# Delta rule: a minimum on the exponent in place of mask products, and a triangular inverse with 64-column products masked on eviction and PE transposes

## The chip, the cores and the metric

The kernel runs on one core of one Trainium2 chip. The metric is the device time of one execution in microseconds, the median over several runs. TensorE is called PE here, its weight loads PEld, VectorE DVE, ScalarE ACT, GpSimd POOL, and SyncE, which issues most DMAs, SP.

## What is computed

Two transformer blocks, one behind the other, on 512 tokens of width 1024. The first has a pooling mixer, latent attention and a mixture of experts; the second has a gated delta rule with 4 heads (width 128) beside sparse attention. The change touches only the delta rule. The reference cuts it into chunks of 64 tokens:

```python
gc = jnp.cumsum(g, axis=-1)
decay = jnp.exp(jnp.where(causal, gc[..., :, None] - gc[..., None, :], -jnp.inf))
kb = k * beta[..., None]
vb = v * beta[..., None]
lmat = jnp.where(strict, jnp.einsum('bhnik,bhnjk->bhnij', kb, k) * decay, 0.0)
tmat = lax.linalg.triangular_solve(lmat + eye, jnp.broadcast_to(eye, lmat.shape),
                                   left_side=True, lower=True, unit_diagonal=True)
u = jnp.einsum('bhnij,bhnjd->bhnid', tmat, vb)
w = jnp.einsum('bhnij,bhnjd->bhnid', tmat, kb * jnp.exp(gc)[..., None])
attn = jnp.einsum('bhnik,bhnjk->bhnij', q, k) * decay
```

A state of 128x128 per head is then carried from chunk to chunk. All of it is fp32. The kernel uses chunks of 128 tokens, so T = 4 chunks, and treats the HA = 4 heads of a chunk side by side in one 128x512 tile.

## The kernel before

The whole second block is one function, `second_block`. Each engine has its own instruction list, written out by hand; the lists are joined by semaphores (`wait_ge`, `then_inc`), and each engine works its list in order. The part around the change has these stages:

- Projections. The last projection tiles (line 1913) and four products that turn the bias round with the last part of the table `levels` (line 1972).
- Chunk preparation, `chunk_products(t)` for the four chunks. PE makes rows of cumulated decay and of beta by broadcast products (lines 1997 and 1998), the products k k and q k (2002, 2003; `kk_done`) and transposes of k and v (2007, 2008). DVE subtracts the column of cumulated decay and limits the difference to zero or less (2286), ACT takes the exponential (1831), POOL multiplies it with the 0/1 masks `strict` and `upper` (1696, 1697), and DVE forms LT (2293, 2294) and AT (2296). PE begins the next chunk when DVE has read its banks (`kv_chunk_ready`, behind line 2304).
- Inverse of the unit triangular matrix by doubling: 7 levels n, in each of them the 4 chunks, 28 steps i = 4 n + t. In a step POOL cuts the off-diagonal blocks of size 2^n out of LT (1709, `step_ready`), PE multiplies them with the inverse so far (2027, `cross_done`), ACT copies the product to SBUF (1843, `cross_ready`), PE multiplies it with the transposed inverse for `inverse` (2409, in `join`) and for `inverseT` (2410), and DVE subtracts both from the old values (2316, 2317). The join of step i stands in PE's list behind the first product of step i + 1. In the last level only `inverseT` is made.
- The u and w products (2040, 2041) with the finished `inverseT`, evicted by DVE (2320) and ACT (1846).
- The state recurrence and the sparse attention, in one loop, and then the output projection. `w_out` is loaded by SP, six of its eight parts behind the chunk preparation, two behind the inverse (1647).

The tile `diff` shares its place with `step_L`, and `decay_row` with `cross`. Banks 0 and 1 take the first products of a step, 2 and 3 those for `inverse`, 4 and 5 those for `inverseT`.

Of the kernel before, what the change touches and what calls it, by code (L numbers as in the profile page):

```python
# [75 lines left out]

def constants():
# [23 lines left out]
    levels = np.zeros((P, 8 * P), np.float32)  # L101
    levels[:, 7 * P:] = part + free == P - 1
    for n in range(7):
        b = 1 << n
        same = part // (2 * b) == free // (2 * b)
        put_at = same & (part % (2 * b) < b) & (free % (2 * b) >= b)
        levels[:, n * P:(n + 1) * P] = put_at
# [1416 lines left out]
def second_block(nc, a, m, out):  # L1524
# [25 lines left out]
    step_L, cross = back.take(2, HA, P), back.take(2, HA, P)  # L1550
    diff, decay_row = step_L, cross
# [8 lines left out]
    levels, w_uv = tables.take(8, P), tables.take(HB, P)  # L1560
# [32 lines left out]
    def flat(ap, h):  # L1593
        return ap[:, h].rearrange("p h n -> p (h n)")

# [6 lines left out]
    with nc.Block() as block:  # L1602

        @block.sync
        def _(sp):
# [10 lines left out]
            for n in range(2, len(GROUPS2)):  # L1616
# [17 lines left out]
                if n == 3:  # L1634

                    sp.wait_ge(sig("small_done"), 2)
                    sp.wait_ge(sig("tile_done"), 5)
                    sp.dma_start(levels, a["levels"].rearrange("p (n c) -> p n c", n=8)).then_inc(sig("levels_loaded"), 16)
                    sp.dma_start(w_uv, a["w_uv_2"][0].rearrange("h r d -> r h d")).then_inc(sig("w_uv_loaded"), 16)
# [14 lines left out]
        def _(pool):  # L1654
# [35 lines left out]

            for t in range(T):
                pool.wait_ge(sig("decay_ready"), t + 1)
                if t >= 1:
                    pool.wait_ge(sig("chunks_ready"), t)
                d = diff[:, t % 2]
                nc.gpsimd.tensor_tensor(inv.rearrange("p (h n) -> p h n", h=HA), d, repeat(strict, HA), ALU.mult).then_inc(sig("strict_ready"), 1)
                nc.gpsimd.tensor_tensor(tmp.rearrange("p (h n) -> p h n", h=HA), d, repeat(upper, HA), ALU.mult).then_inc(sig("upper_ready"), 1)

            pool.wait_ge(sig("levels_loaded"), 16)
            for n in range(7):  # L1700
                for t in range(T):
                    i = n * T + t
                    if i == 0:
                        pool.wait_ge(sig("chunks_ready"), T)
                        pool.wait_ge(sig("upper_ready"), T)
                        pool.wait_ge(sig("strict_ready"), T)
                    if i >= 2:
                        pool.wait_ge(sig("cross_done"), i - 1)
                    nc.gpsimd.tensor_tensor(step_L[:, i % 2], LT[:, t], repeat(levels[:, n, :], HA), ALU.mult).then_inc(sig("step_ready"), 1)
# [17 lines left out]
        def _(act):  # L1727
# [109 lines left out]
            for i in range(7 * T):  # L1837
                act.wait_ge(sig("cross_done"), i + 1)
                if i >= 2:
                    act.wait_ge(sig("joined"), i - 1)  # L1840
                else:
                    act.wait_ge(sig("qg_ready"), T)
                A.activation(cross[:, i % 2], bank[i % 2][:].rearrange("p (h n) -> p h n", h=HA), ACT.Copy).then_inc(sig("cross_ready"), 1)
# [44 lines left out]
        def _(pe):  # L1888
# [80 lines left out]
            for h in range(HB):  # L1969
                if h >= 2:  # L1970
                    pe.wait_ge(sig("bias_turned"), h - 1)
                M.matmul(bank[4 + h % 2][:], levels[:, 7, :], bias[:, h, :], start=True, stop=True).then_inc(sig("bias_done"), 1)
# [45 lines left out]
            for n in range(7):  # L2018
                for t in range(T):
                    i = n * T + t  # L2020
                    if i >= 2:
                        pe.wait_ge(sig("cross_ready"), i - 1)
                    pe.wait_ge(sig("step_ready"), i + 1)
                    if n:
                        pe.wait_ge(sig("inverse_step"), i - T + 1)
                    for h in range(HA):
                        ins = M.matmul(bank[i % 2][:, h * P:(h + 1) * P], step_L[:, i % 2, h, :], ident if n == 0 else inverse[:, t, h, :], start=True, stop=True, skip_group_check=True)  # L2027
                    ins.then_inc(sig("cross_done"), 1)
                    if i >= 1:
                        join(nc, pe, m, i - 1, cross, inverse, inverseT, ident)  # L2030
            join(nc, pe, m, 7 * T - 1, cross, inverse, inverseT, ident)
# [110 lines left out]
        def _(dve):  # L2142
# [132 lines left out]
            dve.wait_ge(sig("gc_ready"), 1)  # L2275
            for t in range(T):
                b0, b1 = 4 * (t % 2), 4 * (t % 2) + 1
                dve.wait_ge(sig("rows_done"), t + 1)
                if t >= 2:
                    dve.wait_ge(sig("strict_ready"), t - 1)  # L2280
                    dve.wait_ge(sig("upper_ready"), t - 1)
                last = bank[b0][:].rearrange("p (h n) -> p h n", h=HA)[:, :, P - 1]
                V.tensor_tensor(egl[:, t, :], last, gc[:, t, :], ALU.subtract)
                for h in range(HA):

                    ins = V.tensor_scalar(diff[:, t % 2, h, :], bank[b0][:, h * P:(h + 1) * P], gc[:, t, h:h + 1], 0.0, ALU.subtract, ALU.min)
# [5 lines left out]
                dve.wait_ge(sig("strict_ready"), t + 1)  # L2292
                chain.link(V.tensor_tensor(LT[:, t], heads(2), inv.rearrange("p (h n) -> p h n", h=HA), ALU.mult))
                chain.link(V.tensor_tensor(LT[:, t], LT[:, t], heads(b1), ALU.mult))
                dve.wait_ge(sig("upper_ready"), t + 1)
                V.tensor_tensor(AT[:, t], heads(3), tmp.rearrange("p (h n) -> p h n", h=HA), ALU.mult).then_inc(sig("chunks_ready"), 1)
# [9 lines left out]
            for i in range(7 * T):  # L2306
                n, t = i // T, i % T
                one = repeat(ident, HA)
                dve.wait_ge(sig("joined"), i + 1)
                prev = one if n == 0 else inverse[:, t]  # L2310
                prevT = one if n == 0 else inverseT[:, t]
                if n:
                    dve.wait_ge(sig("inverse_step"), i - T + 1)
                    dve.wait_ge(sig("inverseT_step"), i - T + 1)
                if n < 6:
                    V.tensor_tensor(inverse[:, t], prev, heads(2 + i % 2), ALU.subtract).then_inc(sig("inverse_step"), 1)
                V.tensor_tensor(inverseT[:, t], prevT, heads(4 + i % 2), ALU.subtract).then_inc(sig("inverseT_step"), 1)
# [80 lines left out]
def join(nc, pe, m, i, cross, inverse, inverseT, ident):  # L2398

    sig, bank = m["sig"], m["bank"]  # L2400
    n, t = i // T, i % T
    pe.wait_ge(sig("cross_ready"), i + 1)
    if i >= 2:
        pe.wait_ge(sig("inverseT_step"), i - 1)
    for h in range(HA):
        o = slice(h * P, (h + 1) * P)
        turned = ident if n == 0 else inverseT[:, t, h, :]
        if n < 6:
            nc.tensor.matmul(bank[2 + i % 2][:, o], turned, cross[:, i % 2, h, :], start=True, stop=True, skip_group_check=True)  # L2409
# [26 lines left out]
```

## Time and profile before

| | us |
|---|---|
| median of 3 runs | 2288.34 |
| lowest and highest | 2287.96, 2292.45 |
| span of the profiled execution | 2281.1 |

| engine | busy us | share of the span |
|---|---|---|
| PE | 1959.4 | 86% |
| PEld | 1373.5 | 60% |
| DVE | 1618.2 | 71% |
| ACT | 1178.7 | 52% |
| POOL | 539.3 | 24% |

The span runs from the first to the last instruction of one profiled execution; the timed runs take some microseconds more. A busy time of PE counts each matmul from its start to its modelled end, and neighbours overlap, so the distance between starts is the better price of one. The clock of PE has two levels, 2.4 GHz (shown as 1.00, or 9 in the page's tenths) and 1.2 GHz (0.50). In the rows, "x8" says that eight instructions are merged, and a bracket says how long the engine stood idle before and what ended that.

### The profile page before, as it was taken

The numbers are of one execution on the slowest core, as the hardware profiler recorded it, in microseconds if no ns is written. First come the engines' busy times: TensorE is split into PE (matmuls) and PEld (weight loads), VectorE is DVE, ScalarE is ACT, GpSimd is POOL, SyncE is SP. The second block draws the span as 40 slices with busy tenths as digits, with TensorE's granted clock in tenths as the row PEclk, the third lists the DMA queues.
The fourth block names the chain that finished last, engine by engine and source line by source line (L and its number), as shares of the span: only waits on it lengthen the run. The fifth ranks groups of instructions, "written<-read, shape, count | busy, mean of one in ns | idle before, by whom it ended". The sixth has DMA issues, their size and how long they took to land. (4 is left out here: it accounts for less than half of the span.)

```text
span 2281.1 us, 25545 instructions
## 1 busy us (share of the span) xinstructions
PE 1959.4 (86%) x8197; PEld 1373.5 (60%) x8198; DVE 1618.2 (71%) x1781; ACT 1178.7 (52%) x1188; POOL 539.3 (24%) x234
## 2 busy tenths in 40 slices
PE   6978839999898998999989989899839979969678
PEld 3355437677676776777767767667614434469543
DVE  3174578888988889888888888888850666644452
ACT  3333237666676676766766667667512453212230
POOL 0030012423324233232242332322350000024100
PEclk9988859999999999999999999999959799979789
DMA  5104447999999999999999999999872011010000
GB/s 166 74 10 157 177 143 263 321 335 331 321 343 323 336 337 320 339 321 329 340 323 338 333 316 341 318 329 341 306 246 68 11 65 37 0 56 1 19 1 37
DMA packets 215696, 500.39 MB, mean 219 GB/s; under 512 B 24657, under 2 KB 26942, under 8 KB 214530
## 3 DMA queue, kind: packets, MB, share of 16 engines
q1 hardware_dynamic: 208450, 473.59, 59.3%
q0 software_dynamic: 7200, 26.22, 3.2%
q8 instruction: 25, 0.41, 0.1%
q14 instruction: 21, 0.17, 0.0%
HBM read 478.76 MB, written 20.98 MB: 219 GB/s over the span
## 5 line engine op out<-in xcount | busy, mean ns | idle before, releaser
L1045 DVE TENSOR_TENSOR part<-ring,part 128x2048 fp32r<-128x2048 f32 x316 | 804.7, 2562 | 160.0 <-ACT part L1119 159.7
L1119 ACT ACTIVATE part<-ring 128x2048 fp32r<-128x2048 f32 x380 | 726.2, 1914 | 317.8 <-DMA ring<-in_w_gate_up 176.4
L1045 POOL TENSOR_TENSOR part<-ring,part 128x2048 fp32r<-128x2048 f32 x64 | 377.3, 5896 | 890.9 <-ACT part L1119 890.6
L1213 PE MATMUL bank<-part,xT_hi 128*128 128x512 f32 x1024 | 423.8, 414 | 1.6 <-issue 1.6
L1214 PE MATMUL bank<-part,xT_hi 128*128 128x512 f32 x1024 | 405.3, 396 | 0.0
L1216 PE MATMUL bank<-part,xT_lo 128*128 128x512 f32 x1024 | 322.0, 395 | 0.0
L1213 PEld LDWEIGHTS bank<-part,xT_hi 128*128 128x128 f32 x1024 | 193.1, 189 | 50.7 <-issue 2.0
L1216 PEld LDWEIGHTS bank<-part,xT_lo 128*128 128x128 f32 x1024 | 192.9, 188 | 47.2
L1213 PE MATMUL bank<-part,actT_hi 128*128 128x512 f32 x512 | 218.6, 427 | 0.4
L1214 PEld LDWEIGHTS bank<-part,xT_hi 128*128 128x128 f32 x1024 | 193.2, 189 | 41.6
L1214 PE MATMUL bank<-part,actT_hi 128*128 128x512 f32 x512 | 208.4, 407 | 0.0
L1913 PE MATMUL bank<-ring 128*128 128x512 f32 x448 | 198.0, 602 | 0.2 <-ACT rest L1805 0.2
L1216 PE MATMUL bank<-part,actT_lo 128*128 128x512 f32 x512 | 164.1, 402 | 0.0
L1913 PEld LDWEIGHTS bank<-ring 128*128 128x128 f32 x448 | 86.8, 194 | 112.3 <-issue 111.0
L1303 DVE SCALAR_TENSOR_TENSOR rest<-rest 128x512 f32<-128x512 f32 x64 | 124.5, 1945 | 2.2
L1213 PEld LDWEIGHTS bank<-part,actT_hi 128*128 128x128 f32 x512 | 100.8, 197 | 34.2 <-issue 13.8
L1196 PE MATMUL bank<-rest 128*128 128x128 f32 x264 | 41.7, 309 | 85.5 <-DVE actT_lo L1316 73.3
L1216 PEld LDWEIGHTS bank<-part,actT_lo 128*128 128x128 f32 x512 | 98.9, 193 | 24.5
L1214 PEld LDWEIGHTS bank<-part,actT_hi 128*128 128x128 f32 x512 | 100.6, 197 | 20.1
L1196 PEld LDWEIGHTS bank<-rest 128*128 128x128 f32 x264 | 32.6, 156 | 99.4 <-issue 87.1
L1133 ACT ACTIVATE rest<-rest 128x512 f32<-128x512 f32 x64 | 40.5, 632 | 98.8 <-DVE rest L1297 98.8
L1202 PE MATMUL bank<-rest 128*128 128x128 f32 x256 | 40.2, 280 | 38.6 <-DVE xT_lo L1312 38.2
(428 smaller groups left out, 2470.6 us busy)
## 6 DMA issues: line engine op xcount, KB each, us to landing
ring<-in_w_gate_up SPq DMA_DIRECT2D x512, 512.0 KB, 6.5
ring<-in_w_down SPq DMA_DIRECT2D x256, 512.0 KB, 5.6
expert_rows<-rest SPq DMA_DIRECT2D x32, 512.0 KB, 6.5
ring<-in_w_in SPq DMA_DIRECT2D x7, 2048.0 KB, 7.9
rest<-in_w_ada SPq DMA_DIRECT2D x8, 1536.0 KB, 6.6
ring<-in_w_out SPq DMA_DIRECT2D x16, 512.0 KB, 5.5
ring<-in_w_in SPq DMA_DIRECT2D x8, 464.0 KB, 6.9
rest<-in_x SPq DMA_DIRECT2D x4, 512.0 KB, 5.7
```

The costliest lines, as they stand in the source:

```text
L1045: (nc.gpsimd if pool else nc.vector).tensor_tensor(lo[c % PARTS], raw(c), hi[c % PARTS].bitcast(F32), ALU.subtract).then_inc(sig("pool_lo_ ...
L1119: nc.scalar.activation(hi[c % PARTS], raw(c), ACT.Copy).then_inc(sig("hi_ready"), 1)
L1133: nc.scalar.activation(sigm[:, h, :], gate[:, h, :], ACT.Sigmoid, scale=ALPHA).then_inc(sig(f"sigm_ready{h}"), 1)
L1196: ins = nc.tensor.transpose(bank[5 - h][:, k * P:(k + 1) * P], xg[:, (4 * h + k) * P:(4 * h + k + 1) * P], ident)
L1202: ins = nc.tensor.transpose(bank[4 + h][:, k * P:(k + 1) * P], act_[:, h, k * P:(k + 1) * P], ident)
L1213: nc.tensor.matmul(outs[g], rows_hi[:, n, :], w_hi[:, k, g, :], start=(first and k == 0), stop=False, skip_group_check=True)
L1214: nc.tensor.matmul(outs[g], rows_hi[:, n, :], w_lo[:, k, g, :], start=False, stop=False, skip_group_check=True)
L1216: ins = nc.tensor.matmul(outs[g], rows_lo[:, n, :], w_hi[:, k, g, :], start=False, stop=(last and k == 1), skip_group_check=True)
L1303: V.scalar_tensor_tensor(out=up[:, h, :], in0=up[:, h, :], scalar=1.0, in1=gate[:, h, :], op0=ALU.add, op1=ALU.mult).then_inc(gated, 1)
L1913: ins = M.matmul(bank[i % 2][0:n, :], w[:, k, c0:c0 + n], hT[:, k, :], start=(k == 0), stop=(k == KT - 1))
```

## The change

The constant `levels` keeps, per level, only 64 columns (the columns of the first halves of the blocks), and gains a table `upper_min`, 0 on and above the diagonal and -1e30 below it. The subtraction of the exponent takes the minimum with that table, so that the exponential is 0 where it has to be, and POOL's two mask products per chunk go. LT is no longer strict; its unwanted entries are masked later. In the inverse PE multiplies the whole LT with the first-half columns of `inverse` (64 columns, strided), DVE masks that product when it takes it from the bank (`mask`), PE multiplies the transposed inverse with these 64 columns (`join`, left out in level 0), and DVE subtracts the result from the first-half columns of `inverse` in place (`step`). The transposed inverse is no longer multiplied out: PE transposes `inverse` after each step (`turn_inverse`) and ACT copies it out. POOL only writes four identities at the start. The diff, cut to its core:

```diff
-    levels = np.zeros((P, 8 * P), np.float32)
+    levels = np.zeros((P, LEVELS), np.float32)
+    levels[:, 7 * HALF:7 * HALF + P] = part + free == P - 1
+    levels[:, 7 * HALF + P:] = np.where(part <= free, 0.0, NEG)
     for n in range(7):
         b = 1 << n
+        first = p[p % (2 * b) < b]
+        same = part // (2 * b) == first[None, :] // (2 * b)
+        levels[:, n * HALF:(n + 1) * HALF] = same & (part % (2 * b) >= b)
...
-    step_L, cross = back.take(2, HA, P), back.take(2, HA, P)
-    diff, decay_row = step_L, cross
+    diff, decay_row = back.take(2, HA, P), back.take(2, HA, P)
+    cross = diff
...
 POOL
-            for t in range(T):
-                pool.wait_ge(sig("decay_ready"), t + 1)
...
-                nc.gpsimd.tensor_tensor(inv..., d, repeat(strict, HA), ALU.mult).then_inc(sig("strict_ready"), 1)
-                nc.gpsimd.tensor_tensor(tmp..., d, repeat(upper, HA), ALU.mult).then_inc(sig("upper_ready"), 1)
-            for n in range(7):
...
-                    nc.gpsimd.tensor_tensor(step_L[:, i % 2], LT[:, t], repeat(levels[:, n, :], HA), ALU.mult).then_inc(sig("step_ready"), 1)
+            pool.wait_ge(sig("tile_done"), 29)
+            for t in range(T):
+                nc.gpsimd.tensor_copy(inverse[:, t], repeat(ident, HA)).then_inc(sig("inverse_begun"), 1)
 ACT
             for i in range(7 * T):
-                act.wait_ge(sig("cross_done"), i + 1)
...
-                A.activation(cross[:, i % 2], bank[i % 2]..., ACT.Copy).then_inc(sig("cross_ready"), 1)
+                act.wait_ge(sig("inverse_turned"), i + 1)
+                A.activation(inverseT[:, i % T], heads(4 + i % 2), ACT.Copy).then_inc(sig("inverseT_step"), 1)
 PE
+            def below(i):
+                n, t = i // T, i % T
+                if i >= 2:
+                    pe.wait_ge(sig("cross_ready"), i - 1)
+                if n:
+                    pe.wait_ge(sig("inverse_step"), i - T + 1)
+                for h in range(HA):
+                    ins = M.matmul(bank[i % 2][:, h * HALF:(h + 1) * HALF], LT[:, t, h, :], firsts(ident if n == 0 else inverse[:, t, h, :], n), start=True, stop=True, skip_group_check=True)
+                ins.then_inc(sig("cross_done"), 1)
+            def join(i):
+                t = i % T
+                pe.wait_ge(sig("cross_ready"), i + 1)
+                pe.wait_ge(sig("inverseT_step"), i - T + 1)
+                if i >= T + 2:
+                    pe.wait_ge(sig("inverse_step"), i - 1)
+                for h in range(HA):
+                    ins = M.matmul(bank[2 + i % 2][:, h * HALF:(h + 1) * HALF], inverseT[:, t, h, :], cross[:, i % 2, h, 0:HALF], start=True, stop=True, skip_group_check=True)
+                ins.then_inc(sig("joined"), 1)
+            def turn_inverse(i):
+                t = i % T
+                pe.wait_ge(sig("inverse_step"), i + 1)
+                if i >= 2:
+                    pe.wait_ge(sig("inverseT_step"), i - 1)
+                for h in range(HA):
+                    ins = M.transpose(bank[4 + i % 2][:, h * P:(h + 1) * P], inverse[:, t, h, :], ident)
+                ins.then_inc(sig("inverse_turned"), 1)
+            for i in range(7 * T + 2):
+                if i < 7 * T:
+                    below(i)
+                if T <= i - 1 < 7 * T:
+                    join(i - 1)
+                if 0 <= i - 2:
+                    turn_inverse(i - 2)
 DVE, chunk preparation
+            dve.wait_ge(sig("levels_loaded"), 16)
...
-                    ins = V.tensor_scalar(diff[:, t % 2, h, :], bank[b0][...], gc[:, t, h:h + 1], 0.0, ALU.subtract, ALU.min)
+                    ins = V.scalar_tensor_tensor(out=diff[:, t % 2, h, :], in0=bank[b0][...], scalar=gc[:, t, h:h + 1], in1=upper_min, op0=ALU.subtract, op1=ALU.min)
...
-                dve.wait_ge(sig("strict_ready"), t + 1)
-                chain.link(V.tensor_tensor(LT[:, t], heads(2), inv..., ALU.mult))
-                chain.link(V.tensor_tensor(LT[:, t], LT[:, t], heads(b1), ALU.mult))
-                dve.wait_ge(sig("upper_ready"), t + 1)
-                V.tensor_tensor(AT[:, t], heads(3), tmp..., ALU.mult).then_inc(sig("chunks_ready"), 1)
+                dve.wait_ge(sig("decay_ready"), t + 1)
+                chain.link(V.tensor_tensor(LT[:, t], heads(2), diff[:, t % 2], ALU.mult))
+                V.tensor_tensor(AT[:, t], heads(3), diff[:, t % 2], ALU.mult)
+                V.tensor_tensor(LT[:, t], LT[:, t], heads(b1), ALU.mult).then_inc(sig("chunks_ready"), 1)
 DVE, inverse
+            def mask(i):
+                n = i // T
+                dve.wait_ge(sig("cross_done"), i + 1)
...
+                V.tensor_tensor(cross[:, i % 2, :, 0:HALF], bank[i % 2][:, 0:HA * HALF]..., m_n, ALU.mult).then_inc(sig("cross_ready"), 1)
+            def step(i):
+                n, t = i // T, i % T
+                old = firsts_of_heads(inverse[:, t], n)
...
+                V.tensor_tensor(old, old, change, ALU.subtract).then_inc(sig("inverse_step"), 1)
+            for i in range(7 * T + 1):
+                if i < 7 * T:
+                    mask(i)
+                if i:
+                    step(i - 1)
```

## Rows read from the trace of the kernel before

**Rows 1.** The page, part 2: granted PE clock in 40 slices, in tenths.

```profile
PEclk9988859999999999999999999999959799979789
```

**Rows 2.** Windows: us; busy PE, PEld, DVE, ACT, POOL (records); clock; DMA; GB/s.

```profile
1993.00:2040.40 47.40, 25.34 (x161) 24.54 (x161) 24.08 (x54) 5.89 (x14) 12.45 (x10) 0.81 0.01 3
2040.40:2115.50 75.10, 74.37 (x640) 74.18 (x640) 33.59 (x52) 16.73 (x28) 29.28 (x29) 0.96 0.11 41
2115.50:2123.70 8.20, 7.46 (x65) 7.28 (x65) 2.77 (x4) 2.39 (x4) 0.00 (x0) 1.00 0.35 128
```

**Rows 3.** Chain of waits, inverse (start, us, what); last row, PE's timeline behind it.

```profile
2054.86 0.89 PE bank L2027 x8
2057.54 0.89 PE bank L2027 x8
...
2115.55 0.49 PE L2040 MATMUL bank<-ring 128*128 128x128 f32 x2 [0.78 <-DVE ring L2317]
```

**Rows 4.** Timeline, chunk preparation: start, us, engine, line, operation, tiles, shape [idle before].

```profile
1997.86 1.14 DVE L2290 TENSOR_TENSOR rest<-rest 128x16 f32<-128x16 f32 x1 [1.38 <-ACT rest L1835]
...
2007.72 1.12 DVE L2286 TENSOR_SCALAR ring<-bank,rest 128x128 f32<-128x128 f32 x4
...
2009.37 0.62 ACT L1831 ACTIVATE ring<-ring 128x512 f32<-128x512 f32 x1
...
2010.07 1.27 POOL L1696 TENSOR_TENSOR rest<-ring,rest 128x512 f32<-128x512 f32 x1 [9.88 <-ACT ring L1831]
...
2011.29 1.27 POOL L1697 TENSOR_TENSOR rest<-ring,rest 128x512 f32<-128x512 f32 x1
2011.44 0.69 DVE L2293 TENSOR_TENSOR ring<-bank,rest 128x512 f32<-128x512 f32 x1 [2.60 <-POOL rest L1696]
...
2012.89 0.69 DVE L2296 TENSOR_TENSOR ring<-bank,rest 128x512 f32<-128x512 f32 x1
2013.50 0.16 DVE L2298 COPY rest<-ring 128x4 f32<-128x4 f32 x1
...
2040.37 3.75 PE L2027 MATMUL bank<-rest,ring 128*128 128x128 f32 x16 [5.61 <-DVE ring L2304]
```

**Rows 5.** Timeline, PE, attention of the first block; line 621 transposes, line 630 64 columns.

```profile
173.17 0.85 PE L621 MATMUL bank<-rest 128*128 128x128 f32 x3
173.81 1.38 PE L630 MATMUL bank<-rest 128*128 128x64 f32 x6
174.98 2.02 PE L613 MATMUL bank<-ring 96*128 96x512 f32 x2
...
179.86 0.60 PE L621 MATMUL bank<-rest 128*128 128x128 f32 x4
180.30 1.00 PE L630 MATMUL bank<-rest 128*128 128x64 f32 x8
181.14 1.08 PE L613 MATMUL bank<-ring 96*128 96x512 f32 x2
```

**Rows 6.** Windows again: inverse, attention (170, 180), router (288), transposes (1709.5), behind them.

```profile
2040.40:2045.90 5.50, 5.50 (x26) 5.50 (x27) 0.00 (x0) 1.19 (x2) 2.25 (x3) 0.50 0.90 316
...
170.00:175.00 5.00, 5.00 (x19) 3.78 (x19) 2.29 (x6) 1.34 (x4) 0.00 (x0) 0.50 0.01 3
180.00:185.00 5.00, 5.00 (x38) 3.86 (x36) 3.38 (x8) 1.56 (x4) 0.00 (x0) 1.00 0.00 0
288.00:298.00 10.00, 10.00 (x50) 10.00 (x49) 9.93 (x6) 5.48 (x4) 0.00 (x0) 0.50 0.43 132
...
1709.50:1718.00 8.50, 5.18 (x18) 3.37 (x19) 2.51 (x4) 2.77 (x4) 3.45 (x6) 0.50 0.06 18
1718.00:1721.00 3.00, 2.66 (x17) 1.60 (x16) 0.00 (x0) 2.71 (x5) 0.00 (x0) 0.96 0.00 0
```

**Rows 7.** Timeline, DVE: a 128x256 and four 128x128 three-operand instructions from a bank.

```profile
2132.42 0.43 DVE L2354 SCALAR_TENSOR_TENSOR rest<-bank,rest 128x256 f32<-128x256 f32 x1 [1.85 <-PE bank L2051]
...
2159.06 1.12 DVE L2338 SCALAR_TENSOR_TENSOR ring<-ring,rest,bank 128x128 f32<-128x128 f32 x4 [5.29 <-PE bank L2091]
```

More of the change, by code:

```diff
@@ L74 @@
 NCON = _at
+HALF = P // 2
+LEVELS = 7 * HALF + 2 * P
 def constants():
@@ L1559, in second_block @@
     tables = Place(rest, keep.at - KT * 208, keep.at)
-    levels, w_uv = tables.take(8, P), tables.take(HB, P)
+    levels, w_uv = tables.take(LEVELS), tables.take(HB, P)
+    turned_round, upper_min = levels[:, 7 * HALF:7 * HALF + P], levels[:, 7 * HALF + P:LEVELS]
     z_a, z_b = keep.take(HA, S), keep.take(HB, S)
@@ L1594, in flat, with firsts, firsts_of_heads, packed @@
         return ap[:, h].rearrange("p h n -> p (h n)")
+    def firsts(ap, n):
+        return ap.rearrange("p (m two b) -> p m two b", two=2, b=1 << n)[:, :, 0, :]
+    def firsts_of_heads(ap, n):
+        return ap.rearrange("p h (m two b) -> p h m two b", two=2, b=1 << n)[:, :, :, 0, :]
+    def packed(ap, n):
+        return ap.rearrange("p (h m b) -> p h m b", h=HA, b=1 << n)
     def delta_chunk(i, step):
@@ L1637, in _ @@
                     sp.wait_ge(sig("tile_done"), 5)
-                    sp.dma_start(levels, a["levels"].rearrange("p (n c) -> p n c", n=8)).then_inc(sig("levels_loaded"), 16)
+                    sp.dma_start(levels, a["levels"]).then_inc(sig("levels_loaded"), 16)
                     sp.dma_start(w_uv, a["w_uv_2"][0].rearrange("h r d -> r h d")).then_inc(sig("w_uv_loaded"), 16)
@@ L1971, in _ @@
                     pe.wait_ge(sig("bias_turned"), h - 1)
-                M.matmul(bank[4 + h % 2][:], levels[:, 7, :], bias[:, h, :], start=True, stop=True).then_inc(sig("bias_done"), 1)
+                M.matmul(bank[4 + h % 2][:], turned_round, bias[:, h, :], start=True, stop=True).then_inc(sig("bias_done"), 1)
             pe.wait_ge(sig("g_ready"), 1)
@@ L2017, in _ @@
             pe.wait_ge(sig("decay_row_ready"), T)
[L2018 to L2030, printed above, removed]
@@ L2284, in _ @@
                 for h in range(HA):
-                    ins = V.tensor_scalar(diff[:, t % 2, h, :], bank[b0][:, h * P:(h + 1) * P], gc[:, t, h:h + 1], 0.0, ALU.subtract, ALU.min)
+                    ins = V.scalar_tensor_tensor(out=diff[:, t % 2, h, :], in0=bank[b0][:, h * P:(h + 1) * P], scalar=gc[:, t, h:h + 1], in1=upper_min, op0=ALU.subtract, op1=ALU.min)
                 ins.then_inc(sig("diff_ready"), 1)
@@ L2395, in _ @@
                 ins.then_inc(sig("x_out"), 1)
[L2398 to L2409, printed above, removed]
-        ins = nc.tensor.matmul(bank[4 + i % 2][:, o], cross[:, i % 2, h, :], turned, start=True, stop=True, skip_group_check=True)
-    ins.then_inc(sig("joined"), 1)
 INPUTS = ["x", "positions", "g_attn_norm", "w_in", "w_pool", "b_pool", "pool_scale", "g_q_a", "w_q_b", "g_kv_a",
```

51 lines of the change are left out of this document (13 added, 38 removed).

## The prediction

> **What bounds the kernel now.** Read first the page's clock line [rows 1]: TensorE (PE) is at its high level almost everywhere except near the end. The change touches three stretches there, so the next view is the busy time of each engine by stretch [rows 2]: the chunk preparation (1993 to 2040.4 us), the inverse (2040.4 to 2115.5) and the u and w products (2115.5 to 2123.7). In the inverse PE is busy 74.37 of 75.10 us with 640 matmul records, while DVE has 33.59, ACT 16.73 and POOL 29.28: PE alone sets its length, and the 28 masked copies of POOL lie beside it. An fp32 product is two records, an fp32 transpose one. The chain of waits [rows 3] gives the pace: 2057.54 - 2054.86 = 2.68 us from one step to the next, for 24 records (8 of line 2027 in 0.89 us, 8 each of lines 2409 and 2410), 0.1117 us per record.
>
> In the chunk preparation PE is busy only 25.34 of 47.40 us. The timeline of one chunk [rows 4] shows a chain through the other engines: four subtractions on DVE, two exponentials on ACT (the second at 2009.37), POOL's `strict` product at 2010.07 for 1.27 us, and only then line 2293 at 2011.44. The three stretches are on the path that sets the end; what follows them is not edited.
>
> **Chunk preparation.** Removed: the POOL products. ACT's exponential ends at 2009.37 + 0.62 = 2009.99; POOL followed 0.08 us behind it, so DVE can. Instead of 2011.44 its first product starts near 2010.07: 1.37 us saved. The three DVE products took 2013.50 - 2011.44 = 2.06 us, the first two, with a chained wait behind each, 0.725 apiece (to 2012.89), the third 0.61; the new order waits once, 0.725 + 0.61 + 0.61 = 1.94, 0.12 saved. The subtractions become a three-operand form: four such took 1.12 us [rows 7], the four old ones also 1.12 [rows 4], no cost. In the first chunk, line 2290, a 128x16 product, took 1.14 us while POOL worked beside it [rows 4]; if POOL held it up, about 1.0 us is gained there, if not nothing. Sum: 3 x 1.49 + 0.12 + (0 to 1.0) = 4.6 to 5.6. What is late next is `kk_done`: DVE's first product also waits for the 16 records behind the row products, and at the low clock these take 16 x 0.213 = 3.4 us [rows 5], against 2010.07 - 2007.72 = 2.35 us that DVE and ACT then need. That can give back up to 1.1 us in two or three chunks. I take 5 saved, bounds 2 to 6.
>
> **POOL and the waits.** The four identity copies that POOL now makes cost about 4 x 1.27 us by its nearest row, behind the last projection tile and some 40 us before level 0 needs them: hidden. They could hold up a DVE instruction as above, 0 to 1.2 us; I take 0, since line 2293 took only its 0.69 us at 2011.44 while POOL's second product (2011.29) ran beside it. DVE's new wait for `levels_loaded` comes after PE's wait for the same load in front of line 1972: nothing. Behind the `mask` wait stands the subtraction of the step before, whose product PE issues later than the one waited for: nothing. The two late `w_out` loads wait for the inverse's end, and only the last stage reads them.
>
> **The inverse: records.** Per step the change issues 4 products of 64 columns (8 records), from level 1 on 4 more (8 records), and 4 transposes (4 records): 12 and 20 records for 24, or 4 x 12 + 24 x 20 = 528 for 640. The question is what a record of 64 columns costs. The first block has them [rows 5]: line 630 multiplies a full 128x128 fp32 operand by 64 columns. At the high level eight of them take 181.14 - 180.30 = 0.84 us, about what eight 128-column records take (0.89); the four transposes in front take 0.44. At the low level six take 174.98 - 173.81 = 1.17 us and three transposes 0.64, 0.213 each. So halving the columns saves almost nothing: only the first record behind transposes is short. At the high level a step is 0.84 + 0.89 + 0.44 = 2.17 us (level 0: 1.28), at the low one (1.17 + 0.43) + 1.71 + 0.85 = 4.16 us (level 0: 2.45).
>
> DVE does two 128x256 products per step, 0.43 us each [rows 7], ACT one 128x512 copy of about 0.62 us: 0.9 and 0.6 us under 2.17. The strided operands have no row. If their stride doubled DVE's time (1.7) it would still lie under PE; if it doubled the 64 columns for PE, the record would be like a 128-column one, which has the same interval. Cost 0.
>
> At the end a chain is added: the last subtraction, four transposes, an ACT copy, 0.43 + 0.85 + 0.62 and some 0.5 of handoffs (an estimate) = 2.4 us at the low level and 2.0 at the high; PE waited 0.78 there [rows 3].
>
> **The inverse: which clock.** This decides the sign. The granted clock by stretch [rows 6] shows: the inverse starts at 0.50, behind a pause of PE of 5.61 us [rows 4]; it stays there for about 5.5 us of back-to-back 128-column products and then has 1.00. After the change the pause is 5.6 - 1.5 = 4.1 us or a little less, and I take it to start low again. What then runs is products with half the columns in the same interval. Two stretches are near. At 288 to 298 PE works without a pause (10.00 of 10.00 us) on 32-column products of the router, and the clock has fallen to 0.50 and stays. At 170 to 175, attention with 64-column products, transposes and, richer than here, 512-column scores, PE is busy 5.00 of 5.00 and stands at 0.50; it comes back to 1.00 only later [rows 5, 6]. The new mix lies between them, and closer to the second only in level 0, where a third of the records are transposes. Against it: the same attention mix holds 1.00 once it has it (180 to 185), so a stage that got up would stay up. I take the low level for the whole inverse.
>
> Transposes do bring the clock up: at 1709.5 to 1718 PE does nothing but transposes, at 0.50, and 1718 to 1721 then has 0.96 [rows 6]. The Trainium skill (TensorE: Matmul & The Clock Gate, Part 4: PE-mode transpose) says the opposite, that the gate does not count them as PE work. By its rule nothing but the thin products would be left to raise the clock and the forecast below would be surer; by the row a rise in level 0 stays possible, and that is why I leave it a chance.
>
> Low: 4 x 2.45 + 24 x 4.16 = 109.6, + 2.4 = 112.0 us. From 2040.37 to 2115.55 it was 75.2 [rows 2, 3]: +36.8. The u and w products, 7.46 us busy at 1.00, then start low: 0 to +7 (all at the low level); I take +2, as the old inverse lost about half of 5.5 us when it started low.
>
> **Sum.** -5 + 36.8 + 2 = +33.8. The profiled span is 2281.1 us, the median of the timed runs 2288.34, 7.2 us lie around it and stay: span 2281.1 + 33.8 = 2314.9, time 2288.3 + 33.8 = 2322. Own range: 29 to 38 from the bounds of the chunks and the late start, with 4 us for the next stage's clock: 2311 to 2331.
>
> **Rivals.**
> Warm. The inverse reaches 1.00 soon, as the old one did, or starts with it because the gap is shorter. 4 x 1.28 + 24 x 2.17 = 57.2, + 2.7 for a start at the low level, + 2.0 = 62, 13 less than 75.2; with the chunks -18: 2270, faster. For it: PE never waits, and 180 to 185 holds 1.00 on 64-column work. Against: 288 to 298. The point from which it decides is the first steps, level 0 above all. The Trainium skill (same page, Why this matters for your kernels) ties the high level to uninterrupted matmuls and the low one to idle gaps; by that rule this rival is what happens, 2270. The busy row at 288 to 298 does not agree.
> Partly. It rises on the way. Each step at the high level is 2.0 us shorter; risen after half of the steps, 2322 - 28 = 2294. 2275 to 2311.
> Thin products pay. A 64-column record here costs half a 128-column one, 0.056 or 0.107 us. Step 1.34 or 2.6 us: 2249 at the high level, 2280 at the low. Rows 5 speak against it at both levels; it is the case in which the change does what its columns say.
>
> **How the numbers follow.** Low 0.75, partly 0.08, warm 0.14, thin products 0.03. Predicted 2322. The low case's own range holds about 0.72; to leave out no more than 0.2 the range takes in the partly case: 2275 to 2331. About 0.2% (4.6 us) can be told from no change. Faster: 0.14 + 0.03 + a quarter of the partly case = 0.19; same 0.02; slower 0.79.
>
> **What would show it.** Right: granted clock near 0.5 through the inverse with PE busy throughout, steps 4.1 to 4.2 us apart, records at 0.213, some 528 of them; line 2293's successor right behind ACT; u and w starting low. Wrong: clock 1.00 with steps at 2.2 us (warm), records under 0.1 us (thin products pay), or PE waiting for DVE or ACT within the steps, which would mean that a strided operand or a chain was mis-sized.

## The result and the profile after

The changed kernel takes 2317.39 us (median of 4 runs, 2310.3 to 2322.91), the kernel before 2288.15 in the same series (4 runs, 2270.87 to 2292.45): ratio 1.0138, 95% interval 1.0098 to 1.0179. It is slower, by 1.4%. The profiled execution took 2317.09 us, its span 2315.3.

The page's clock line of the changed kernel answers to [rows 1]:

```profile
PEclk9988859999999999999999999999867999955689
```

The two slices that the inverse mostly fills (the fifth and fourth from the end) stand at 5, the low level; in [rows 1] the slice that lies wholly in the inverse, the fourth from the end, had 9.

The view of windows, same columns as [rows 2], of chunk preparation, inverse, u and w, and all that follows:

```profile
1996.30:2037.60 41.30, 24.54 (x160) 23.70 (x160) 22.75 (x53) 5.76 (x14) 0.45 (x2) 0.83 0.01 3
2037.60:2147.00 109.40, 108.66 (x529) 108.22 (x529) 23.35 (x56) 16.72 (x28) 0.00 (x0) 0.51 0.07 29
2147.00:2157.40 10.40, 9.73 (x64) 9.54 (x64) 2.71 (x4) 2.39 (x4) 0.00 (x0) 0.76 0.30 102
2157.40:2315.30 157.90, 117.20 (x400) 69.19 (x400) 65.24 (x150) 34.65 (x82) 15.05 (x18) 0.84 0.03 14
```

The inverse issues 528 records (the 529th lies on the window's edge) where it issued 640, PE still waits for nobody (108.66 busy of 109.40 us), and yet it is 34 us longer: the granted clock is 0.51. The same view with the inverse cut at 2039.3 us:

```profile
2037.60:2039.30 1.70, 1.64 (x15) 1.67 (x15) 0.43 (x1) 0.00 (x0) 0.00 (x0) 0.99 0.86 340
2039.30:2147.00 107.70, 107.01 (x516) 106.55 (x515) 22.92 (x55) 16.72 (x28) 0.00 (x0) 0.50 0.06 24
```

It does not start low, as the old one did [rows 6]. It starts at 1.00 behind a pause, runs its first 15 or so 64-column records at that level, falls, and stays at 0.50 for all the rest, with PE busy 107.01 of 107.70 us. The Trainium skill (TensorE: Matmul & The Clock Gate, Why this matters for your kernels) ties the low level to idle gaps between bursts; a gap does precede the fall, but 107.7 us of gapless work that stays low do not agree with it.

The chain of waits in the inverse (start, us, what) answers to [rows 3]:

```profile
2047.31 1.60 PE bank L2027 x8
2048.91 1.71 PE bank L2038 x8
2050.62 0.85 PE bank L2048 x4
2051.47 1.60 PE bank L2027 x8
```

One step: below (line 2027), join (2038), four transposes (2048), 2051.47 - 2047.31 = 4.16 us for 20 records, where 24 records took 2.68. The timeline (columns as in [rows 4]) shows three places of the preparation, then both ends of the inverse:

```profile
1991.37 2.74 POOL L1713 COPY ring<-rest 128x512 f32<-128x512 f32 x4 [221.81 <-PE bank L1913]
...
2001.06 0.18 DVE L2314 TENSOR_TENSOR rest<-rest 128x16 f32<-128x16 f32 x1 [1.38 <-ACT rest L1839]
...
2012.63 0.69 DVE L2317 TENSOR_TENSOR ring<-bank,ring 128x512 f32<-128x512 f32 x1 [1.75 <-PE bank L2003]
...
2037.66 3.89 PE L2027 MATMUL bank<-rest,ring 128*128 128x64 f32 x24 [3.75 <-issue]
...
2144.38 1.91 PE L2048 MATMUL bank<-rest,ring 128*128 128x128 f32 x8
...
2146.98 0.79 PE L2066 MATMUL bank<-ring 128*128 128x128 f32 x2 [0.69 <-ACT ring L1843]
```

The fifth line is the last eight transposes, the sixth the u product behind the last copy of ACT. POOL's four identity copies end 2 us before the chunks start. The 128x16 product that took 1.14 us beside POOL [rows 4] takes 0.18. And in the second chunk, whose first products run at the low level, DVE's first product waits for line 2003, the second half of the `kk` records: what the prediction named as late next.

The table counts a stage from the start of its first PE instruction to that of the next, in the profiled execution of each kernel (the experiments follow below). "Before" is all ahead of the chunks; of it the edits touch only the size of the `levels` load and, where the inverse is the new one, POOL's identity copies at its end. "Rest" is all behind u and w; no kernel of this study edits it.

| kernel | before | chunks | inverse | u, w | rest | span |
|---|---|---|---|---|---|---|
| kernel before | 1993.15 | 47.22 | 75.18 | 8.10 | 157.43 | 2281.1 |
| changed | 1996.32 | 41.34 | 109.32 | 10.43 | 157.85 | 2315.3 |
| e1_wide | 1991.94 | 40.59 | 62.96 | 8.10 | 152.67 | 2256.3 |
| e2_chunk_only | 1994.04 | 39.87 | 75.48 | 8.09 | 150.49 | 2268.0 |
| e3_kick | 1994.46 | 41.39 | 58.80 | 8.10 | 159.72 | 2262.5 |
| e4_turn_twice | 1991.15 | 41.22 | 73.84 | 8.10 | 150.79 | 2265.1 |
| e5_wide_below | 1993.39 | 41.33 | 59.07 | 8.10 | 159.37 | 2261.3 |
| e6_wide_kick | 1996.89 | 40.42 | 60.20 | 8.10 | 159.34 | 2264.9 |
| e7_wide_level0 | 1998.39 | 41.99 | 58.96 | 8.09 | 159.45 | 2266.9 |
| e8_chunk_kick | 1999.35 | 39.86 | 72.60 | 8.10 | 160.56 | 2280.5 |
| e9_wide_same_chip | 1990.31 | 40.46 | 62.92 | 8.10 | 152.69 | 2254.5 |
| e10_wide_kick_same_chip | 1985.66 | 40.57 | 60.20 | 8.10 | 159.41 | 2253.9 |
| e11_wide_half_kick | 1998.08 | 41.36 | 60.20 | 8.10 | 150.81 | 2258.5 |

Changed less before: +3.17 - 5.88 + 34.14 + 2.33 + 0.42 = 34.2 us.

### The profile page after: what moved, and what is told of

Same layout as the page of the kernel before. It is cut to its first block and busy times, and to the rows that moved or that the text cites. A ratio compares the mean times of both kernels' runs of the same rounds, so it can differ in the third digit from the quotient of the medians.

```text
span 2315.3 us, 25282 instructions
## 1 busy us (share of the span) xinstructions
PE 2005.9 (87%) x8085; PEld 1417.7 (61%) x8086; DVE 1603.2 (69%) x1785; ACT 1179.6 (51%) x1188; POOL 497.1 (21%) x202
## 5 line engine op out<-in xcount | busy, mean ns | idle before, releaser
L1220 PE MATMUL bank<-part,actT_hi 128*128 128x512 f32 x512 | 221.7, 433 | 0.4
L1221 PE MATMUL bank<-part,actT_hi 128*128 128x512 f32 x512 | 210.7, 412 | 0.0
```

The lines of the kernel that those rows point to most:

```text
L1220: nc.tensor.matmul(outs[g], rows_hi[:, n, :], w_hi[:, k, g, :], start=(first and k == 0), stop=False, skip_group_check=True)
L1221: nc.tensor.matmul(outs[g], rows_hi[:, n, :], w_lo[:, k, g, :], start=False, stop=False, skip_group_check=True)
```

## The experiments

The theory is the prediction's: the inverse is slow because its thin (64-column) products leave the clock low, and its fewer records are worth what they promise as soon as the clock is high. The rivals: the clock is low for another reason, such as the pause ahead or the transposes, or something else than the clock makes the step long. The kernel before took 2284.15 us (11 runs, 2277.04 to 2291.76) in the series of e1 to e4, 2281.53 (12 runs, 2272.86 to 2292.46) in that of e5 to e7, 2285.48 (11 runs, 2282.04 to 2292.04) in that of e8 to e11. Where an edit adds lines, the line numbers behind it move by 2 to 6; e2 and e8 remove lines, and there they move back.

**e1_wide.** The changed kernel with both products 128 columns wide again; the mask and the subtraction read the same 64 columns as before, the other 64 are ignored.

```diff
-ins = M.matmul(bank[i % 2][:, h * HALF:(h + 1) * HALF], LT[:, t, h, :], firsts(..., n), ...)
+ins = M.matmul(bank[i % 2][:, h * P:(h + 1) * P], LT[:, t, h, :], both_halves(..., n), ...)
...
-ins = M.matmul(bank[2 + i % 2][:, h * HALF:(h + 1) * HALF], inverseT[:, t, h, :], cross[:, i % 2, h, 0:HALF], ...)
+ins = M.matmul(bank[2 + i % 2][:, h * P:(h + 1) * P], inverseT[:, t, h, :], cross[:, i % 2, h, :], ...)
```

> The changed kernel with all its products widened back to 128 columns: PE multiplies both halves of the columns, DVE still takes the first 64 only, so the outputs are the same and every wait, strided operand, mask and transpose stays. Theory A (the thin products leave PE at the low clock, and a record costs the same with 64 as with 128 columns): the inverse starts at 0.50, rises as the old one did, steps come down from 4.16 to 20 x 0.1117 = 2.2 us, the inverse takes 63 to 67 us for 109, the time is about 2271 us (2265 to 2278), faster than both kernels. Theory B (the length comes from strided operands, masks or the new chain of waits, and the clock is a consequence): more columns cost time or nothing, the step stays at 4.2 us or more, the time at 2317 us or above.

Measured: 2258.09 us, ratio to before 0.9887 (0.9868 to 0.9907). Windows of the inverse, cut where the clock rises:

```profile
2032.50:2038.70 6.20, 6.17 (x29) 6.20 (x30) 1.85 (x5) 0.00 (x0) 0.00 (x0) 0.50 0.96 374
2038.70:2095.40 56.70, 56.02 (x501) 55.55 (x500) 21.47 (x52) 16.68 (x28) 0.00 (x0) 1.00 0.04 15
```

The same number of records, twice the columns, and 46.4 us less in the inverse. It entered at 0.50 and rose 29 records later, which the thin one, once low, never did. The inverse came out as the theory said; the whole came out below the expectation mostly because two stages that nobody edited here were shorter in this execution (before the chunks 1991.94, rest 152.67).

**e2_chunk_only.** The kernel before with the minimum on the exponent and without POOL's two mask products; the old inverse stays.

```diff
-ins = V.tensor_scalar(diff[:, t % 2, h, :], bank[b0][...], gc[:, t, h:h + 1], 0.0, ALU.subtract, ALU.min)
+ins = V.scalar_tensor_tensor(out=diff[:, t % 2, h, :], in0=bank[b0][...], scalar=gc[:, t, h:h + 1], in1=upper_min, op0=ALU.subtract, op1=ALU.min)
...
-dve.wait_ge(sig("strict_ready"), t + 1)
...
-dve.wait_ge(sig("upper_ready"), t + 1)
+dve.wait_ge(sig("decay_ready"), t + 1)
```

> The kernel before with the first half of the change alone: the minimum with a table on the exponent, POOL's two mask products per chunk gone, the inverse as before. Theory A: the chunk preparation takes 41 us for 47 (the shorter chain through the engines is on the path), the inverse keeps its 75 us because its 128-column products raise the clock as before, the time is 2282 us (2279 to 2286). Rival: the shorter chunk only moves the wait to PE's own products, the stretch stays at 46 us or more and the time at 2288.

Measured: 2270.38 us, ratio 0.9939 (0.992 to 0.9958), 13.8 us less than before. Windows of chunks, inverse and rest, then (timeline of DVE) the 128x16 product:

```profile
1994.00:2033.90 39.90, 23.09 (x160) 22.28 (x161) 22.73 (x53) 5.78 (x14) 2.41 (x2) 0.86 0.02 3
2033.90:2109.30 75.40, 74.69 (x640) 74.51 (x640) 33.55 (x52) 16.72 (x28) 29.46 (x29) 0.96 0.11 42
...
2117.40:2268.00 150.60, 110.30 (x400) 65.67 (x400) 65.12 (x150) 34.69 (x83) 15.05 (x18) 0.90 0.04 15
```

```profile
1998.77 0.18 DVE L2280 TENSOR_TENSOR rest<-rest 128x16 f32<-128x16 f32 x1 [1.38 <-ACT rest L1827]
```

The chunks gain 7.35 us by themselves; the other half of the gain, 6.94 us, lies in the rest, whose granted clock is 0.90 here and 0.84, over the same code, in the kernel before and the changed one. That was in no expectation. The 128x16 product again takes 0.18 us with POOL idle.

**e3_kick.** The changed kernel, thin products and all, with 16 idle 128-column products in the pause ahead of the inverse (their output is overwritten).

```diff
+for n in range(16):
+    M.matmul(bank[0][:, 0:P], upper, ident, start=True, stop=True, skip_group_check=True)
```

> The changed kernel with 16 idle 128-column products (32 records, about 3.6 us at the high clock) put into PE's pause of 3.75 us in front of the inverse; their results are overwritten. Theory A with two stable levels (thin products do not raise the clock, but hold it): the inverse starts at 1.00 and stays, steps 2.17 us, the inverse about 60 us, the time about 2272 us (2266 to 2280). Rival A2 (thin products cannot hold the high level either): the clock falls within the first steps and the rest runs at 4.16 us per step, the inverse 100 us or more, the time 2312 to 2320. Theory B: as A2, steps of 4.16 us whatever the clock.

Measured: 2265.2 us, just under the expected range, ratio 0.9917 (0.9893 to 0.9941). Windows of the idle products and of the inverse:

```profile
2031.90:2035.80 3.90, 3.77 (x34) 3.58 (x32) 3.81 (x8) 0.00 (x0) 0.00 (x0) 1.00 0.16 18
2035.80:2094.60 58.80, 58.05 (x528) 57.51 (x528) 23.32 (x56) 16.72 (x28) 0.00 (x0) 1.00 0.14 54
```

The identical inverse, 528 thin records and transposes, now has 1.00 from end to end and takes 58.80 us in place of 109.32. So thin products can hold the high level for a whole stage, as the idle ones ahead let them do here, and once the clock had fallen in the changed kernel they held the low one: two levels that both last. And 32 records of work that nobody needs cost nothing, as they lie in a pause (chunks with them 41.39 us, 41.34 without), and take 50 us off the inverse.

**e4_turn_twice.** The changed kernel, every transpose of `turn_inverse` made twice.

```diff
-for h in range(HA):
+for h in [*range(HA), *range(HA)]:
     ins = M.transpose(bank[4 + i % 2][:, h * P:(h + 1) * P], inverse[:, t, h, :], ident)
```

> The changed kernel with every PE transpose of the inverse made twice (112 records more, same result). If transposes count for the clock, as the stretch of transposes alone in the first trace suggests: the clock rises in level 0 and stays, steps then take 2.17 + 0.44 = 2.6 us, the inverse 75 to 85 us, the time 2283 to 2295, shorter with more work. If they do not count (the Trainium skill, TensorE: Matmul & The Clock Gate, Part 4: PE-mode transpose): 0.50 throughout, steps of 4.16 + 0.85 = 5.0 us, the inverse about 131 us, the time about 2340 us.

Measured: 2270.86 us, ratio 0.9943 (0.9919 to 0.9966). Windows of the inverse:

```profile
2032.30:2033.90 1.60, 1.53 (x14) 1.56 (x15) 0.35 (x1) 0.00 (x0) 0.00 (x0) 1.00 0.84 312
2033.90:2040.60 6.70, 6.70 (x34) 6.70 (x34) 2.35 (x7) 0.60 (x1) 0.00 (x0) 0.50 0.95 385
2040.60:2106.20 65.60, 64.93 (x596) 64.69 (x594) 20.64 (x49) 16.13 (x27) 0.00 (x0) 1.00 0.00 1
```

112 transposes more, 35.5 us less in the inverse. It enters at 1.00 and falls 1.6 us later, just as the changed kernel does, but then it rises again, with nothing but transposes added. The time came out 12 us under the lower end of the expectation: the inverse took 73.84 us where 75 to 85 were expected, and the rest, 150.79 us, was short as in e2. The Trainium skill (TensorE: Matmul & The Clock Gate, Part 4: PE-mode transpose) has it that the gate does not count transposes as work; this run, like the row at 1718 [rows 6], says that they bring the clock up.

**e5_wide_below.** Only the first product of a step is wide, join stays thin.

```diff
-ins = M.matmul(bank[i % 2][:, h * HALF:(h + 1) * HALF], LT[:, t, h, :], firsts(..., n), ...)
+ins = M.matmul(bank[i % 2][:, h * P:(h + 1) * P], LT[:, t, h, :], both_halves(..., n), ...)
```

> The first product of a step is 128 columns wide again, the second stays at 64. Theory (the clock decides, and a step needs enough columns for it to rise): the clock starts the inverse at .50 and rises to 1.00 early, as in the kernel with both products wide; then a step is 0.89 + 0.89 + 0.44 = about 2.2 us, the inverse 62 to 66 us and the time 2255 to 2275. Rival (any thin product in the step keeps the low level): a step stays near 1.6 to 1.7 + 1.71 + 0.85 = 4.2 us, the inverse near 109 us and the time near 2315.

A single execution: 2263.09 us, 18 under the median of before. Windows of the inverse and the rest:

```profile
2034.70:2093.70 59.00, 58.31 (x528) 57.72 (x528) 23.34 (x56) 16.68 (x28) 0.00 (x0) 1.00 0.14 54
...
2101.80:2261.30 159.50, 118.89 (x400) 70.58 (x400) 65.39 (x150) 34.69 (x83) 15.06 (x18) 0.82 0.03 14
```

The inverse is 1.00 throughout, 59 us. It was expected to start low and rise; here it started high, behind a pause of 3.75 us like the changed kernel's, and did not fall.

**e7_wide_level0.** Only the 16 products of below in level 0 are wide, the other 192 of below and join are thin.

```diff
+columns = both_halves(ident, n) if n == 0 else firsts(inverse[:, t, h, :], n)
+width = P if n == 0 else HALF
```

> Only the first level's products of below are wide; all later ones are thin as in the changed kernel. Theory (thin products hold a level but do not raise it): the clock rises during the first level and then stays at 1.00 through the thin levels, whose steps take 2.2 us; the inverse is 62 to 66 us and the time 2258 to 2272, ratio .988 to .995. Rival (thin products let the clock fall again, so the kick only helped by its own length): steps go back to 4.16 us after the first level, the inverse is 100 to 109 us and the time 2307 to 2317.

Measured: 2268.56 us, ratio 0.993 (0.9904 to 0.9956); all five executions lie between 2262.81 and 2269.01. Windows of the inverse and the rest, then PE's timeline at its start:

```profile
2040.30:2099.30 59.00, 58.19 (x528) 57.61 (x528) 23.34 (x56) 16.73 (x28) 0.00 (x0) 1.00 0.14 53
2107.40:2266.90 159.50, 118.98 (x400) 70.71 (x400) 65.32 (x150) 34.66 (x82) 15.05 (x18) 0.82 0.03 14
```

```profile
2040.38 2.96 PE L2033 MATMUL bank<-rest,ring 128*128 128x128 f32 x24 [3.74 <-issue]
...
2048.59 1.00 PE L2033 MATMUL bank<-ring 128*128 128x64 f32 x8
2049.43 1.05 PE L2044 MATMUL bank<-ring 128*128 128x64 f32 x8
2050.32 0.61 PE L2054 MATMUL bank<-rest,ring 128*128 128x128 f32 x4
2050.76 1.00 PE L2033 MATMUL bank<-ring 128*128 128x64 f32 x8
```

This is the sharpest of the pairs. Both kernels come out of the same pause (3.74 and 3.75 us) at 1.00, and in both the clock had risen 1.5 us ahead of that pause, 14 records before it:

```profile
2026.30:2032.40 6.10, 6.09 (x28) 6.10 (x29) 1.20 (x5) 1.08 (x3) 0.00 (x0) 0.50 0.00 0
2032.40:2033.90 1.50, 1.50 (x14) 1.27 (x12) 0.79 (x2) 0.13 (x2) 0.00 (x0) 0.99 0.00 0
...
2028.40:2035.10 6.70, 6.03 (x28) 6.06 (x29) 1.76 (x6) 1.01 (x2) 0.00 (x0) 0.50 0.00 0
2035.10:2036.60 1.50, 1.50 (x14) 1.30 (x12) 0.76 (x2) 0.20 (x2) 0.00 (x0) 0.99 0.00 0
```

The first two lines are the changed kernel's windows, the others those of e7. So neither the pause nor the moment of the last rise tells the two apart. The changed one falls 1.6 us into the inverse among its thin level-0 products. This one, with level 0 wide, does not, and then runs its 24 thin steps at 2050.76 - 2048.59 = 2.17 us for 54 us without falling. The rival (a fall behind level 0, 100 to 109 us) is out. The rise of e4 and e5 also lies 1.5 us ahead of their pause, and they side with the same two: e4, thin in level 0, falls, and e5, wide there, does not. That a wide level 0 also lifts a low clock is not in this profile, which started high; e1, whose level 0 is the same as this one, shows the rise within it.

**e6_wide_kick.** e1's wide products and e3's idle ones together, as the candidate for the best version; against e1:

```diff
+for n in range(16):
+    M.matmul(bank[0][:, 0:P], upper, ident, start=True, stop=True, skip_group_check=True)
```

> Both products wide, and 16 idle 128-column products in the pause ahead of the inverse. Theory (what the wide kernel still loses is its start at .50, some 7 us long, half of which full speed gives back): the inverse stands at 1.00 from its first step, 27 steps of 2.2 us = about 60 us in place of 63, and the time is 3 us under the wide kernel alone, near 2255, ratio .985 to .990. Rival (the idle products lie on the path): they add 2 to 4 us ahead of the inverse, the sum is nought and the time 2257 to 2262.

Measured: 2263.19 us, ratio 0.9913 (0.989 to 0.9937). Timeline of PE at the idle products, then windows of inverse and rest:

```profile
2032.74 3.74 PE L2018 MATMUL bank<-rest 128*128 128x128 f32 x32
2037.31 2.96 PE L2033 MATMUL bank<-rest,ring 128*128 128x128 f32 x24 [0.84 <-issue]
```

```profile
2037.30:2097.50 60.20, 59.43 (x528) 58.83 (x528) 23.33 (x56) 16.72 (x28) 0.00 (x0) 1.00 0.13 52
...
2105.60:2264.90 159.30, 118.87 (x400) 70.55 (x400) 65.29 (x150) 34.62 (x82) 15.01 (x18) 0.82 0.03 14
```

Neither side of the expectation held. The inverse is at 1.00 from its first step, 60.20 us, 2.8 less than e1's, and the idle products are not on the path (PE stands idle 0.84 us behind them). But the rest takes 159.34 us, 6.7 more than e1's, and it is unedited in both. In the table so far the rest goes with its granted clock (about 150.6 us at 0.90, 152.7 at 0.88, 157.6 at 0.84, 159.5 at 0.82), and the four kernels at 0.82 are those whose inverse is high from its first record. So a new theory: a high entry is paid back behind the inverse. The last four runs try it.

**e8_chunk_kick, e9_wide_same_chip, e10_wide_kick_same_chip, e11_wide_half_kick.** In one series: e2 with e3's idle products ahead of the old inverse; e1 again; e6 again; e6 with 8 idle products in place of 16.

```diff
-for n in range(16):
+for n in range(8):
     M.matmul(bank[0][:, 0:P], upper, ident, start=True, stop=True, skip_group_check=True)
```

> The kernel with the new chunk preparation and the old inverse, and 16 idle 128-column products in the pause ahead of the inverse. Question: is a high entry into the inverse paid back behind it? Theory (a high entry lowers the clock of the unedited stages behind it, whatever the inverse): the inverse stands at 1.00 from its start and takes about 72 to 73 us in place of 75.5, the rest has 0.82 and takes 159 us in place of 150.5, and the time is 2273 to 2280. Rival (the rest's clock has nothing to do with the entry): the inverse gains the same, the rest stays near 151 to 153 us, and the time is 2264 to 2269.

> The kernel with both products wide, once more, in one series with the two below, so that they can be set side by side: 2256 to 2260 us, ratio to before .987 to .991, inverse near 63 us with a start at .50, rest near 153 us. If the entry differs from one execution to the next, the inverse may be 60 us and the rest 159 instead.

> Wide products and 16 idle ones, once more beside the wide kernel without them. Theory (the high entry gains 2.8 us in the inverse and loses more behind it): 3 to 7 us slower than the wide kernel, rest near 159 us at 0.82. Rival (the series before were not comparable): the same time or 3 us less.

> Wide products and 8 idle ones, 1.8 us long, at the start of the pause. Theory (what decides the rest is whether the inverse is entered high): if 8 hold the clock, it is as with 16, inverse 60 us, rest 159 us, 2260 to 2265 us; if they do not, it is as without them, inverse 63 us, rest 153 us, 2256 to 2260 us. Rival (the rest's clock comes from where its start falls in time): an inverse and a rest that do not go together so.

Measured: e8 2275.59 us, ratio 0.9943 (0.9923 to 0.9964); e9 2257.23, 0.9879 (0.9859 to 0.9899); e10 2263.03, 0.989 (0.9868 to 0.9913); e11 2264.22, 0.9903 (0.9886 to 0.9919). Windows of inverse and rest of e8, then of e11:

```profile
2039.20:2111.80 72.60, 71.82 (x640) 71.64 (x640) 33.60 (x52) 16.72 (x28) 29.38 (x29) 1.00 0.11 44
...
2119.90:2280.40 160.50, 120.30 (x400) 71.66 (x400) 65.24 (x150) 34.66 (x82) 15.05 (x18) 0.82 0.03 14
```

```profile
2039.40:2099.60 60.20, 59.43 (x528) 58.85 (x528) 23.34 (x56) 16.72 (x28) 0.00 (x0) 1.00 0.13 53
...
2107.70:2258.50 150.80, 110.31 (x400) 65.39 (x400) 65.21 (x150) 34.63 (x82) 15.01 (x18) 0.90 0.04 14
```

e8 went as the theory said: inverse 72.60, rest 160.56 at 0.82; e9 and e10 came out within their expectations too. e11 did not: its inverse is high from the start and its rest has 0.90 and 150.81 us, in the fastest of its six executions. The new theory falls as a rule. Left is the rival named for e11, that the rest's clock comes from where its start falls in time. The traces bear it out in part. Behind the rest's start the clock first falls after 2.7 to 3.0 us in the five executions with a rest of 159.3 to 159.7 us (e3, e5, e6, e7, e10), after 3.4 us in the two with 152.7 (e1, e9), and after 4.5 to 5.0 us in the three with 150.5 to 150.8 (e2, e4, e11). But the kernel before (4.2 us, rest 157.4), the changed one (4.7 us, 157.9) and e8 (3.9 us, 160.6) do not fit that order, and no run moved the start alone, so what sets the clock of the rest stays open. Idle products on top of wide ones gain their 2.8 us in the inverse every time and bring nothing to the whole: the medians of e10 and e11 lie 6 and 7 us above e9's, with intervals that overlap. The best version measured is that with both products wide and nothing else, 2258.09 and 2257.23 us in its two series, 1.1 to 1.2% under the kernel before.

## Why the prediction was right, and where its steps missed

Predicted 2322, measured 2317.39: slower, by the mechanism named, 4.6 us under. The span came out even closer, 2315.3 for 2314.9, and that is luck: the misses of the stages (before +3.2, chunks -0.9, inverse -2.7, u and w +0.3, rest +0.4) nearly cancel. The 4.6 us lie in a reading, "7.2 us lie around it and stay": the time of an execution is only 1.8 to 1.9 us over its span in all runs of this study (2317.09 and 2315.3 here), so the other 5.4 us are what the profiled execution of the kernel before was shorter than its median. Nor do the terms of the range add up as stated: 36.8 with the chunks' -2 to -6 and the late start's 0 to 7 gives 31 to 42, not 29 to 38; the measured 34.2 lies in both. By steps, each from the table of stages:

**Records and their rate: held.** 528 records, 0.21 us each at the low level, steps of 4.16 us as worked out from [rows 5]. A 64-column record behind another costs nearly what a 128-column one costs: e1's eight wide records of below start-to-start take 0.89 us at the high level, e7's thin ones 0.84. With the inverse at 1.00 from end to end, half of the columns are worth 1.4 us (58.80 in e3, 60.20 in e6). What the change does save is records, and these pay only at the high level: 58.80 us in e3 against 72.60 for the old inverse that entered high (e8).

**Which clock: right level, wrong entry.** The prediction let the inverse start low and stay low, judged by its two nearest rows, the router's 32-column products and the low attention [rows 6]. It stayed low, but it had started high; the argument that it "starts low again" missed. The pause was 3.75 us, for 4.1 or a little less. Of the kernels without idle products, the four with a pause of 3.74 or 3.75 us (changed, e4, e5, e7) entered at 1.00, those with 4.41 (e1, e2, e9) and the kernel before with 5.61 at 0.50, the clock having fallen within the pause. By the prediction's own words a high start was the rival "warm" ("or starts with it because the gap is shorter"), so that the sign came out right is in part luck. The fall itself is in its row at 288 to 298: the router's 32-column products start at 1.00 and have 0.51 from 288 on:

```profile
286.00:288.00 2.00, 1.44 (x13) 1.47 (x14) 1.90 (x5) 2.00 (x3) 0.00 (x0) 1.00 0.00 0
288.00:290.00 2.00, 2.00 (x12) 2.00 (x11) 1.93 (x3) 2.00 (x3) 0.00 (x0) 0.51 0.00 0
```

The prediction also said that a stage that got up would stay up, by the attention that holds 1.00 [rows 6]: this failed for thin products right behind the pause, and held in e3 and e7, where idle or wide products stood between. So the rival "warm" had about the right price (62 us; e3 58.80, e7 58.96), and 16 products of other width decide between it and the forecast.

**Length of the inverse: 109.3 for 112.0.** The records took 109.32 - 0.69 = 108.63 us for 109.6, since the first 15 ran at the high level. The tail was mis-sized: 2.4 us were laid behind the last step, of which the four transposes were already in its 4.16 us, and the last subtraction (2144.63 us) ran beside the eight transposes. PE's idle time before u is 0.69 us, where 0.78 stood before.

**Chunks: -5.9 for -5, bounds -2 to -6, partly by luck.** From one first row product of PE to the next (the last to the inverse), the four chunks got shorter by 1.12, 0.98, 3.20 and 0.58 us. In the first the 128x16 product fell from 1.14 to 0.18 us, the whole of the "about 1.0" that was left open, though line 2293 also waited for POOL's first product, which ended only at 1998.96 us, so the term has two causes. The Trainium skill (GPSIMD Engine Reference, Key points) says that POOL shares its SBUF interfaces with VectorE, with contention where an instruction of VectorE has two SBUF inputs, as this one has; the pair 1.14 and 0.18 agrees. The give-back by `kk_done` came in the second and fourth chunk, which start at the low level: line 2317 waits 1.75 and 1.79 us there, 1.25 in the third, where ACT is what it waits for, so 0.5 us each of the 1.1 allowed. The third chunk got 1.7 us more than its 1.49 because PE made its row products at the high level (2.06 us from the first of them to the subtraction) and in the kernel before at the low one (3.79); in the fourth 0.4 us went the other way. The sum had no term for that clock; without it the chunks would have gained some 4.5 us, by these figures an estimate. e2 got 7.35 us from the same edit, at a clock of 0.86 in the chunks for 0.83.

**u and w: +2.33 for +2.** Clock 0.76 over the stage, as assumed for a late rise.

**What was not in the sum.** The work ahead of the chunks took 3.17 us longer. In the thirteen profiled executions it spreads over 13.7 us (1985.66 to 1999.35), of which 11.2 lie between e6 and e10, one and the same kernel; the rest, which nobody edited, spreads over 10.1 us (150.49 to 160.56). The prediction allowed 4 us for the next stage's clock; that allowance is too small for this kernel, and a difference of a few us between two of its versions says little without the table of stages.

## What to carry to other kernels

Halving the columns of an fp32 product with a full 128x128 operand hardly shortened the record here (1.4 us of a stage of 60), and it can cost the clock: before thinning a product, look in the trace for a stretch that already runs such records and read both their interval and the granted clock there. Leaving the products wide was the fastest version here. Where a stage has to be thin, entering it at the high level is not enough, as the changed kernel and e4 entered high and fell; a few wide products at its start, or idle work in the pause ahead of it, held the level here, and the windows show whether it holds. Price a change stage by stage, as unedited stages behind it can move by more than the edit.

## What was not expected of the hardware

Both levels lasted in the same instruction stream: 0.50 over 107.7 us (changed) and 1.00 over 58.8 us (e3). Of four kernels that left the same pause at 1.00, the two with thin products at the start of the inverse fell 1.6 us in, and the two with wide ones there did not. Work that was added to the changed kernel took time off its inverse three times: 32 idle records 50.5 us, 112 transposes 35.5 us, twice the columns 46.4 us. And the same unedited stages behind it took 150.5 to 160.6 us as their granted clock went from 0.90 to 0.82.
